# Retention with projection and band matmuls between its pieces, and RMSNorms at the ends of phases

**Profiler page.** One profiled execution on the slowest core, in us unless ns is written; L12 is line 12 of the kernel. 1 busy time (PEld: TensorE's weight loads), 2 busy tenths in 40 slices (PEclk: granted clock), 3 DMA queues, 4 the chain that ended last, 5 costly groups with the idle time before them and its releaser, 6 DMA issues.

```text
span 3686.9 us, 40417 instructions; the slowest of 8 cores (3657.2 to 3686.9 us)
## 1 busy us (share of the span) xinstructions
PE 3071.4 (83%) x15000; PEld 1467.8 (40%) x15000; DVE 1401.5 (38%) x2003; ACT 1034.9 (28%) x2089; POOL 240.7 (7%) x217
## 2 busy tenths in 40 slices
PE   4938999987593899998759389999876938999977
PEld 2424444433242444443324344444333424444433
DVE  2452555214245354511433535551133353555113
ACT  1021555112102155511211315551121131555012
POOL 0000000000000000000000000000000000000000
PEclk9968999998696899999879699999987968999988
DMA  9936999998593699999859269999986916999993
GB/s 165 153 49 92 127 150 144 149 165 114 141 153 44 92 131 150 143 153 165 116 141 152 36 92 141 147 139 156 163 128 132 153 26 93 147 152 137 157 164 77
DMA packets 430705, 472.81 MB, mean 128 GB/s; under 512 B 5040, under 2 KB 424112, under 8 KB 425904
## 3 DMA queue, kind: packets, MB, share of 16 engines
q0 software_dynamic: 421200, 426.26, 83.5%
q1 hardware_dynamic: 9312, 43.97, 3.5%
HBM read 879.68 MB, written 16.78 MB: 243 GB/s over the span
## 4 chain that ended last, share of the span: by engine, by line
PE 82%; DVE 7%; issue 4%; ACT 3%; DMA 3%; SPq 0%; DVEq 0%; ACTq 0%
PE ps L399 80%; PE ps L402 3%; ACT arena L413 3%; DMA h<-x 2%; DVE arena L421 2%; DVE arena L416 2%; DMA out<-arena 1%; DVE actT L416 1%; DVE arena L427 1%; DVE Wst L416 1%; DVE g_sum L542 0%; DVE arena L513 0%; ACT L413 0%; SPq L430 0%; DVEq L195 0%
## 5 line engine op out<-in xcount | busy, mean ns | idle before, releaser
L399 PE MATMUL ps<-actT,wsl 128*128 128x512 bf16 x5504 | 1219.0, 386 | 0.0
L399 PE MATMUL ps<-wsl,actT 128*128 128x512 bf16 x4608 | 1017.8, 382 | 0.0
L399 PEld LDWEIGHTS ps<-actT,wsl 128*128 128x128 bf16 x5504 | 545.6, 99 | 671.7 <-issue 84.6
L427 DVE SCALAR_TENSOR_TENSOR arena<-arena,cwsb 128x512 f32<-128x512 f32 x688 | 516.3, 750 | 584.0 <-ACT arena L413 548.1
L413 ACT ACTIVATE arena<-ps 128x512 f32<-128x512 f32 (+4 forms) x628 | 361.4, 581 | 1142.8 <-PE ps L399 1052.4
L399 PEld LDWEIGHTS ps<-wsl,actT 128*128 128x128 bf16 x4608 | 453.4, 99 | 550.8 <-issue 16.4
L399 PE MATMUL ps<-wsl,arena 128*128 128x512 bf16 x2752 | 598.4, 381 | 0.0
L402 PE MATMUL ps<-identsb,arena 128*128 128x128 bf16 x1184 | 125.8, 288 | 409.1 <-DVE arena L421 358.9
L399 PEld LDWEIGHTS ps<-wsl,arena 128*128 128x128 bf16 x2752 | 270.2, 98 | 327.6 <-issue 12.2
L416 DVE TENSOR_TENSOR h<-ps,h 128x512 f32<-128x512 f32 x128 | 88.5, 692 | 785.1 <-PE ps L399 778.4
L413 ACT ACTIVATE arena<-arena 128x512 f32<-128x512 f32 (+1 forms) x192 | 129.4, 674 | 834.8 <-DVE arena L427 303.2
(11 more groups left out here) (50 smaller groups left out, 839.0 us busy)
## 6 DMA issues: line engine op xcount, KB each, us to landing
wsl<-w_up POOLq DMA_DIRECT2D x80, 2048.0 KB, 18.8
wsl<-w_in POOLq DMA_DIRECT2D x40, 2048.0 KB, 18.1
wsl<-w_down POOLq DMA_DIRECT2D x32, 2048.0 KB, 18.6
wsl<-w_out POOLq DMA_DIRECT2D x16, 2048.0 KB, 18.2
wsl<-ple_gate_w POOLq DMA_DIRECT2D x16, 2048.0 KB, 27.0
wsl<-w_down POOLq DMA_DIRECT2D x16, 1408.0 KB, 19.5
h<-x SPq DMA_DIRECT2D x16, 1024.0 KB, 14.9
out<-arena SPq DMA_DIRECT2D x16, 1024.0 KB, 9.1
```

What stands on the lines that cost most here:

```text
L399: A("pe", lambda e: e.matmul(out, lhsT=lhsT, rhs=rhs, start=start, stop=stop), r=[lhsT, rhs], w=[out])
L427: A(eng, lambda e: e.scalar_tensor_tensor(out=out, in0=in0, scalar=scalar, in1=in1, op0=op0, op1=op1), r=rr, w=[out])
```

**Old kernel.**

| what | value |
|---|---|
| time of the profiled execution | 3688.42 us |
| span of its slowest core | 3686.9 us |
| spans of the eight cores | 3657.2 to 3686.9 us |
| busy TensorE (PE) | 3071.4 us, 83% of the span |
| busy VectorE (DVE) | 1401.5 us, 38% |
| busy ScalarE (ACT) | 1034.9 us, 28% |
| share of TensorE in the chain that ended last | 82% |
| weight queue, share of the 16 DMA engines | 83.5% |

**Computes.**

```python
a = rmsnorm(h, norm1_w)
u, q, k, v, g = split(a @ w_in)                 # 1024 columns each
pool = einsum('bsgc,gcd->bsgd', window_mean(u) - u, pool_w) * pool_scale
r = retention_chunkwise(rotary(q), rotary(k) * dk**-0.5, v)   # chunks of 128
r = silu(g) * head_groupnorm(r, ret_gn_w)
h = h + concat([pool, r]) @ w_out
gate, val = split(causal_dwconv(rmsnorm(h, norm2_w) @ w_up))  # 2 x 5504
h = h + (silu(gate) * val) @ w_down
h = h + sigmoid(rmsnorm(h, norm3_w) @ ple_gate_w) * (p @ ple_proj_w)
out = rmsnorm(h, final_norm_w)
```

**Modification.** The two column blocks of `u` leave the input projection and become eight units of 16 matmuls. These and four units of band matmuls are handed out one at a time between the pieces of retention. The band results go into the first half of `actT` in place of a buffer of their own. Norms 2 and 3 move into the last column block of the projection before them, sub-tile by sub-tile; every norm computes its scale per sub-tile. The preparation of `p` moves to the start of the down projection.

```diff
+        def norm_elem(s):
+            rstd_sub(s)
+            ts(abf[s % 2], h[:, s, :], rsc(s), None, ALU.mult)
...
         def norm_to_T(widx):
             for s in range(NSUB):
-                act(abf[s % 2], h[:, s, :], AF.Square, accum_out=st_ss[:, s:s + 1])
-            rstd_from_ss()
...
+                norm_elem(s)
+                norm_tr(widx, s)
...
         def phase_in():
-            for n in range(10):
+            for n in (2, 3, 4, 5, 6, 7, 8, 9):
...
+        def phase_mix_tail(T):
+            slab0 = load_slab(w_in_d[:, 0:512], KC, 512)
+            slab1 = load_slab(w_in_d[:, 512:1024], KC, 512)
+            fillers = []
+            for s_ in range(NSUB):
+                fillers.append(("u", s_, lambda s_=s_: in_unit(0, s_, slab0)))
+                fillers.append(("u", s_, lambda s_=s_: in_unit(1, s_, slab1)))
+            for s_ in range(NSUB):
+                fillers.append(("b", s_, lambda s_=s_: band_unit(T, s_)))
+            pieces = [("A1", 0), ("A2", 0), ("B", 0)]
+            for s_ in range(1, NSUB):
+                pieces += [("A1", s_), ("A2", s_), ("C", s_ - 1), ("B", s_)]
+            pieces.append(("C", NSUB - 1))
...
+            for kind, s_ in pieces:
+                if kind == "A1":
+                    ret_A1(s_)
+                elif kind == "A2":
+                    ret_A2(s_)
+                elif kind == "B":
+                    ret_B(s_)
+                else:
+                    while u_done[s_] < 2:
+                        run_filler()
+                    ret_C(s_)
+                run_filler()
+            while fi < len(fillers):
+                run_filler()
             act(ulast, zu[:, NSUB - 1, :], AF.Copy)
...
         def phase_out():
...
                     tt(hv, ps[b][:], hv, ALU.add)
+                    if n == 3:
+                        if s >= 2:
+                            norm_tr(1, s - 2)
+                        norm_elem(s)
+            for s in range(NSUB - 2, NSUB):
+                norm_tr(1, s)
...
-        def phase_down():
+        def phase_down(T):
+            p_prep(T)
...
+                        if n == 3 and pi == 2:
+                            hv = h[:, s, n * 512:(n + 1) * 512]
+                            tt(hv, ps[banks[s]][:], hv, ALU.add)
+                            if s >= 2:
+                                norm_tr(2, s - 2)
+                            norm_elem(s)
...
         def phase_final(T):
             for s in range(NSUB):
-                act(abf[s % 2], h[:, s, :], AF.Square, accum_out=st_ss[:, s:s + 1])
-            rstd_from_ss()
...
+                rstd_sub(s)
                 og = ostage[s % 2]
```

More of the change, by code:

```diff
@@ L309, in build_nc @@
         carry = sb("carrysb", [128, 86 * 2], F32)
-        st_ss = sb("st_ss", [128, 4], F32)
-        st_rstd = sb("st_rstd", [128, 4], F32)
+        st_ss = sb("st_ss", [128, 64], F32)
+        st_rstd = sb("st_rstd", [128, 64], F32)
         g_sum = sb("g_sum", [128, 8], F32)
@@ L317, in build_nc @@
         g_rstd = sb("g_rstd", [128, 8], F32)
-        ARENA_B = 88064
+        ARENA_B = 88320
         arena = sb("arena", [128, ARENA_B // 2], BF16)
@@ L345, in build_nc @@
         stt = carve(83968, 4096, F32)
-        muT = carve(67584, 8192, BF16).rearrange("p (c t) -> p c t", c=8)
         hidT = carve(0, NFC * TT * 2, BF16).rearrange("p (f t) -> p f t", f=NFC)
@@ L350, in build_nc @@
         sgt = [carve(73984 + 2048 * i, 2048, F32) for i in range(5)]
-        p32 = carve(0, 4096, F32).rearrange("p (s f) -> p s f", s=NSUB)
-        pbf = carve(4096, 2048, BF16).rearrange("p (s f) -> p s f", s=NSUB)
-        pT = carve(6144, 2048, BF16).rearrange("p (c t) -> p c t", c=2)
+        p32 = carve(44032, 4096, F32).rearrange("p (s f) -> p s f", s=NSUB)
+        pbf = carve(84224, 2048, BF16).rearrange("p (s f) -> p s f", s=NSUB)
+        pT = carve(86272, 2048, BF16).rearrange("p (c t) -> p c t", c=2)
         sgm = [carve(8192 + 2048 * i, 2048, F32) for i in range(2)]
@@ L446, in build_nc, with ssc, rsc, rstd_sub @@
         A("dve", lambda e: e.memset(carry[:], 0.0), w=[carry[:]])
[L448 to L451, removed]
+        def ssc(s):
+            return st_ss[:, s * 16:s * 16 + 1]
+        def rsc(s):
+            return st_rstd[:, s * 16:s * 16 + 1]
+        def rstd_sub(s):
+            act(abf[s % 2], h[:, s, :], AF.Square, accum_out=ssc(s))
+            ts(rsc(s), ssc(s), 1.0 / D, NORM_EPS, ALU.mult, ALU.add)
+            act(rsc(s), rsc(s), AF.Sqrt)
+            rs = rsc(s)
+            A("dve", lambda e: e.reciprocal(out=rs, in_=rs), r=[rs], w=[rs])
@@ new lines, in norm_elem, with norm_tr @@
+        def norm_elem(s):
+            rstd_sub(s)
+            ts(abf[s % 2], h[:, s, :], rsc(s), None, ALU.mult)
+        def norm_tr(widx, s):
+            ab = abf[s % 2]
+            for g in range(4):
+                b = nb()
+                pb = psb(b)
+                for j in range(4):
+                    c = g * 4 + j
+                    tr(pb[:, j * 128:(j + 1) * 128], ab[:, c * 128:(c + 1) * 128])
+                src = pb[:, 0:512].rearrange("p (c t) -> p c t", c=4)
+                dst = actT[:, g * 4:(g + 1) * 4, s * 128:(s + 1) * 128]
+                wb = nwc[:, widx * 16 + g * 4: widx * 16 + g * 4 + 4].unsqueeze(2).broadcast_to([128, 4, 128])
+                tt(dst, src, wb, ALU.mult)
@@ L484, in rotary, with in_unit, ret_A1 @@
             tt(dst.rearrange("p (hh e) -> p hh e", hh=4), rt1.rearrange("p (hh e) -> p hh e", hh=4), gb, ALU.mult)
+        def in_unit(n, s, slab):
+            b = nb()
+            for kc in range(KC):
+                mm(ps[b][:], actT[:, kc, s * 128:(s + 1) * 128], slab[:, kc, :], kc == 0, kc == KC - 1)
+            if n < 2:
+                act(zu[:, s, n * 512:(n + 1) * 512], ps[b][:], AF.Copy)
+            elif n < 4:
+                rotary(b, zq[:, s, (n - 2) * 512:(n - 1) * 512], s, 0, (n - 2) * 4)
+            elif n < 6:
+                rotary(b, zk[:, s, (n - 4) * 512:(n - 3) * 512], s, 3, 8 + (n - 4) * 4)
+            elif n < 8:
+                act(zv[:, s, (n - 6) * 512:(n - 5) * 512], ps[b][:], AF.Copy)
+            else:
+                act(zsg[:, s, (n - 8) * 512:(n - 7) * 512], ps[b][:], AF.Silu)
         def phase_in():
-            for n in range(10):
+            for n in (2, 3, 4, 5, 6, 7, 8, 9):
                 slab = load_slab(w_in_d[:, n * 512:(n + 1) * 512], KC, 512)
                 for s in range(NSUB):
[L490 to L504, removed]
+                    in_unit(n, s, slab)
+        def ret_A1(s):
             bq = nb()
@@ L513, in ret_A, with ret_A2 @@
             A("dve", lambda e: e.tensor_copy(out=kT, in_=pbk), r=[pbk], w=[kT])
+        def ret_A2(s):
             bs = [nb(), nb()]
@@ L560, in ret_C @@
                gnwc[:].unsqueeze(2).broadcast_to([128, 8, 128]), ALU.mult)
[L562 to L588, removed]
-                    else:
-                        act(dst, src, AF.Copy, scale=1.0 / POOL_WINDOWS[g])
-            act(ulast, zu[:, NSUB - 1, :], AF.Copy)
[L592 to L597, removed]
@@ new lines, in build_nc, with band_unit @@
+        muT = actT[:, 0:8, :]
+        def band_unit(T, s):
+            first = (T == 0 and s == 0)
+            b = None
+            for g in range(4):
+                if g % 2 == 0:
+                    b = nb()
+                for m in range(2):
+                    c = 2 * g + m
+                    o = ps[b][:, ((g % 2) * 2 + m) * 128:((g % 2) * 2 + m + 1) * 128]
+                    mm(o, zu[:, s, c * 128:(c + 1) * 128], bands3[:, (8 + g) if first else g, :], True, first)
+                    if not first:
+                        prev = zu[:, s - 1, c * 128:(c + 1) * 128] if s > 0 else ulast[:, c * 128:(c + 1) * 128]
+                        mm(o, prev, bands3[:, 4 + g, :], False, True)
+                src = ps[b][:, (g % 2) * 256:(g % 2 + 1) * 256].rearrange("p (m t) -> p m t", m=2)
+                dst = muT[:, 2 * g:2 * g + 2, s * 128:(s + 1) * 128]
+                if first:
+                    tt(dst, src, invcnt0[:, g * 128:(g + 1) * 128].unsqueeze(1).broadcast_to([128, 2, 128]), ALU.mult)
+                else:
+                    act(dst, src, AF.Copy, scale=1.0 / POOL_WINDOWS[g])
@@ new lines, in phase_mix_tail, with run_filler @@
+        def phase_mix_tail(T):
[11 more added lines that the diff above has]
+            pieces.append(("C", NSUB - 1))
+            fi = 0
+            u_done = [0] * NSUB
+            def run_filler():
+                nonlocal fi
+                if fi < len(fillers):
+                    kind, s_, fn = fillers[fi]
+                    if kind == "u":
+                        u_done[s_] += 1
+                    else:
+                        assert all(u == 2 for u in u_done)
+                    fn()
+                    fi += 1
+            for kind, s_ in pieces:
[5 more added lines that the diff above has]
+                    ret_B(s_)
+                else:
```

(39 more changed lines are left out.)

**Effect.** New time over old: 0.946, so faster.

The changed kernel takes 3492.37 us (median of 9 runs), the kernel before 3694.83 us (median of 8). The ratio is 0.946, with a 95% interval of 0.9441 to 0.9478. On eight cores single executions of any of these kernels are slowed by a lower clock on part of the chip; they are left out of every ratio here, though not of the two medians, so a kernel can have few times left.

What follows compares the result with a forecast made beforehand. TensorE was taken as the bound, losing time waiting for VectorE and ScalarE chains. Savings of 15 + 7 + 7 + 18 = 47 us a tile, 188 for four tiles off 3688, gave 3500 us, between 3430 and 3590.

Steps and rivals of the forecast that it cites:

- sum of 47 us a tile: Whole tile: 15 from retention, 7 before up, 7 after down, 18 between tiles; 188 us for four tiles, off 3688.
- Mixing, forecast 15 us a tile: Retention and pool stage: 41 us of work moves into retention, 26 come back as a longer chain, 15 saved.
- the term of 7 us for a half clock during the fillers: Retention: some 7 us more because the clock there was 0.64, at which a unit runs up to twice as long.
- The 41 us of work: Eight projection units, 28 us, and the pool stage's band part, about 13, go into retention.
- the 19 us by which the fillers were to lengthen retention: Retention chain: fillers ahead of the first B piece and between A2 and B of two sub-tiles add about 19 us.
- Norm 2, forecast 7: Norm before the up projection, a 20 us stretch: the chain after the last matmul shrinks but stays; 7 us saved.
- Norm 3, forecast 11 less 4: Norm after the down projection, a 29 us stretch: 11 us saved, less 4 for preparing p at the start of down.
- Between two tiles, forecast 18: Final norm, loads and first norm, together 67 us: shorter first norm plus earlier outputs and loads, 18 us saved.
- The norm's own part: First norm, from landing of x to first projection: 20.2 us, about 8 remaining when done sub-tile by sub-tile.
- the further 5 to 6 us for outputs and loads that start earlier: Between tiles: outputs and loads start 5 to 6 us earlier, counted within the 18 us saved.
- The rival that would have brought no gain: Fillers at half clock throughout and weight transfers becoming the wait: about 3640 us; within 2% was given 0.07.

Runs made afterwards that it cites:

- the first experiment: The kernel before with only the mixed retention added, all norms and the preparation of p as before; 3573.63 us, ratio 0.9755 to the kernel before.

**Why the prediction was right, and where its terms were off.**

The prediction was 3500 us, between 3430 and 3590; the kernel takes 3492.37. The main cause is the one it gave: TensorE stood idle while VectorE and ScalarE worked through chains of small steps, and it now either has other matmuls to do there or gets the result sooner. TensorE's waits fell from 589 us (the sum of all its waits in the trace before) to 412, at almost the same busy time (3071.4 and 3058.0 us), and the span fell by 196.3 us. Two separate parts make it up. With the mixed retention alone the ratio to the kernel before was 0.9755 (0.9726 to 0.9783), and only the stretch from projection to output projection became shorter, by 21 us a tile. With the norms alone it was 0.9743 (0.9597 to 0.989), and that stretch had its old length (230.2 us a tile) while output projection and norm 2 took 68.4 us and the stretch between tiles 52.2, as with the whole change.

The sum of 47 us a tile was nearly what came, 49 (196.3 over four tiles). Its terms were off in two places that offset each other, so that the total came within 8 us is partly luck.

- Mixing, forecast 15 us a tile, gave 21.2. The step that was off is the term of 7 us for a half clock during the fillers. The 41 us of work that were to leave the projection and the pool stage left them, and the 19 us by which the fillers were to lengthen retention were right: from its first transpose to the transposes of its last result (piece C) it grew from 70.9 to 90.2 us, the mean of four tiles. But the granted clock did not stay at the 0.64 of the kernel before, it was 0.81 in the second tile: with the gaps filled the clock was another one. Seven of the eight units of 16 matmuls ran in 3.62 us there, at 2.4 GHz; one took 4.83, after 6.64 us of idle TensorE.
- That the lengthening comes from the fillers' place between the scores and the outputs was shown: with the same fillers moved to where TensorE waits for the group norm or for a copy, first transpose to last C took 76.0 us in place of 90.2, and the stretch from first projection to output projection 193.3 in place of 208.6. How much of it is their matmuls and how much the bands' waits for ScalarE's copies was not separated.
- Norm 2, forecast 7, gave 7.3. The chain shrank and did not vanish, as said: after the last matmul 12 us remain of 20.6, and VectorE is busy for 12.79 of the last 13.80 us before up.
- Norm 3, forecast 11 less 4, gave 7.8. The wait after the last down matmul fell from 28.7 to 13.5 us (mean of four tiles); of that the preparation of `p` at the start of down took back 3.4, and down itself, with transposes and waits between its last matmuls, 3.6.
- Between two tiles, forecast 18, gave 13.0, three times; the start and the end of the kernel, which hold the same two norms, gave 9.3 and 5.9. The norm's own part was forecast to shrink by 12 and did so by almost 14: from the last sub-tile's landing to the first projection matmul 6 us in place of 20. The step that failed is the further 5 to 6 us for outputs and loads that start earlier. The first output does go out earlier, 6.9 us after the last gate matmul in place of 13.3, but the last x lands as late as ever, about 45 us after it. The transfers now stand beside the third weight slab for the next projection, which is requested as soon as the gate ends: the DMA engines were busy 0.88 of that stretch in place of 0.68. Before, the slab was requested at the same point, but it landed after 21.0 us, and the first output went out 13.3 us into that; now the slab lands after 44.1 us (second tile). With that slab held back until x had landed, the last x was there 6.9 us sooner, and the stretch took 45.1 us on average in place of 51.7.

The rival that would have brought no gain, fillers at half clock throughout and weights that come too late, did not happen: the clock rose to 0.81, and TensorE waited for weights for 0.8 us in the whole span, although the weight queue's share rose from 83.5% to 86.5%.

On the transfers the Trainium skill, "DMA: Bandwidth & Descriptors", section "Issuing engines are not separate DMA queues", says that transfers issued by different engines run on the same 16 DMA engines and interleave. The trace agrees: GpSimd's slab and SyncE's loads are on different queues, and without the slab beside them the loads of x between two tiles landed in 13.2 us on average in place of 17.7.

**What to carry to other kernels.**

Work put into the waits of an in-order engine is nearly free only where the engine waits; one place earlier in the program it can lengthen the chain by most of its duration, so place it by the chain, piece by piece. A norm at the end of a projection can start sub-tile by sub-tile before the last matmul, but here what then remained was VectorE's work for several sub-tiles, not one sub-tile's latency. Before you count on a transfer that starts earlier, look at what it will run beside: a prefetch with tens of microseconds to spare can eat the head start of a load that the next stage waits for.

**What the hardware showed that was not expected.**

- The clock of a chain with gaps is not fixed by the chain: retention was at 0.64 with 18.46 us of TensorE work in 71 us, and at 0.81 with 51.59 us in 89.3. Idle stretches of 5.36 and 6.64 us inside it were still followed by matmuls at 1.2 GHz (eight in 1.01 us; others of the kind take 0.61).
- The cores of one execution differed where nothing was changed. Up, down and norm 3 took 482.3 to 482.9 us a tile on cores 0 to 3 of the profile before and 475.6 to 476.0 on cores 4 to 7; in the second tile's up projection the granted clock was 0.98 and 1.00. Over four tiles that is some 27 us, about as much as the median spans of the two halves differ (3684.7 and 3658.7 us). On the chip of the experiments the same kernel took 3662.46 and 3664.28 us, and all eight cores of the first experiment were like the faster half. Why the clock was lower on those four cores is not shown.
